# A conditioned attention and expert layer: how the first third of the w_ada product is loaded and computed

## The diff under test

The first 2048 columns of w_ada are loaded as eight tiles of 128 rows x 2048 columns (1 MB, runs of 8 KB), two to a slot, each with a semaphore of its own. TensorE computes them alone: the vector (one column of silu(c), repeated 32 times) is the stationary operand, the weights are the moving one, and the four groups of 512 columns go to four groups of 32 partitions of one PSUM bank. VectorE copies the bank, TensorE transposes it four times, and VectorE takes shift1 and scale1 from the columns. b_ada comes once, as float32, into 12 partitions; rows 4 to 11 start from it on VectorE, and their matmul with the bfloat16 parts is gone. VectorE's work on the rotary angles now stands before the copy. ScalarE's queue issues b_ada and the positions early, and the other small loads after `u_t`.

```diff
-FRONT = [("ada", 0), ("ada", 1), ("ada", 2), ("ada", 3), ("in", 1), ("in", 2), ("in", 3), ("ada", 4),
+FRONT = [("ada1", 0), ("ada1", 1), ("ada1", 2), ("ada1", 3), ("in", 1), ("in", 2), ("in", 3), ("ada", 4),
...
+        def ada1_source(k):
+            return w_ada[0][k * P:(k + 1) * P, 0:4 * HALF]
...
# SyncE
-            sp.wait_ge(raw_cleared, 1)
-            for m in range(3):
-                sp.dma_start(b_ada_raw[32 * m:32 * m + 12, :],
-                             b_ada[0].rearrange("(j n) -> j n", j=12)).then_inc(ld_b_ada, 16)
...
+                if u[0] == "ada1":
+                    for q in range(2):
+                        k = 2 * u[1] + q
+                        sp.dma_start(unit_view(u)[:, q, :], ada1_source(k)).then_inc(ada1_landed[k], 16)
+                    continue
...
# ScalarE
+            act.wait_ge(raw_cleared, 1)
+            act.dma_start(ada_bias[0:12, :], b_ada[0].rearrange("(j n) -> j n", j=12)).then_inc(ld_b_ada, 16)
+            act.dma_start(pos_i, positions.to_broadcast([P, S])).then_inc(ld_pos, 16)
...
-            act.dma_start(pos_i, positions.to_broadcast([P, S])).then_inc(ld_pos, 16)
+            act.wait_ge(ada_cols_ready, 1)
+            act.wait_ge(xn_t_done, 1)
+            for k in range(KT):
+                nc.scalar.activation(u_t[:, k, :], bank[k // 2][:, (k % 2) * S:(k % 2 + 1) * S], ACT.Identity,
+                                     bias=shift1[:, k:k + 1], scale=scale1[:, k:k + 1]).then_inc(u_t_ready, 1)
+
             act.dma_start(masks, mask_table.rearrange("p (g k n) -> p g k n", g=NG, k=2)).then_inc(ld_masks, 16)
...
             act.dma_start(b_router_sb, b_router).then_inc(ld_router, 16)
-
-
-            act.wait_ge(ada_cols_ready, 1)
-            act.wait_ge(xn_t_done, 1)
-            for k in range(KT):
-                nc.scalar.activation(u_t[:, k, :], bank[k // 2][:, (k % 2) * S:(k % 2 + 1) * S], ACT.Identity,
-                                     bias=shift1[:, k:k + 1], scale=scale1[:, k:k + 1]).then_inc(u_t_ready, 1)
...
# VectorE, ada(j) for j = 4 to 11
-                step(nc.vector.tensor_scalar(acc, w[:, 0, :], c_silu[:, 0:1], None, ALU.mult))
-                tiles = DVE_KT if j < 4 else KT
-                for k in range(1, tiles):
+                step(nc.vector.tensor_scalar(acc, ada_bias, ident[:, j:j + 1], None, ALU.mult))
+                for k in range(KT):
...
-            split(b_ada_raw, ada_parts[:, :])
-            for j in range(4):
-                ada(j)
-            dve.wait_ge(acc_read, 4)
-            for q in range(4):
-                nc.vector.tensor_copy(shift1[:, q:8:4], bank[4 + q][:, 0:2])
-                last = nc.vector.tensor_scalar(scale1[:, q:8:4], bank[4 + q][:, 2:4], 1.0, None, ALU.add)
-            last.then_inc(ada_cols_ready, 1)
...
+            dve.wait_ge(ada1_used, KT)
+            nc.vector.tensor_copy(ada1_rows, ADA_BANK[:, :]).then_inc(ada1_copied, 1)
+            dve.wait_ge(ada1_turned, 1)
+            cols = COL_BANK[:, :].rearrange("p (q g r) -> p g q r", q=4, g=4)[:, :, :, 0]
+            nc.vector.tensor_copy(shift1.rearrange("p (g q) -> p g q", g=2), cols[:, 0:2])
+            nc.vector.tensor_scalar(scale1.rearrange("p (g q) -> p g q", g=2), cols[:, 2:4], 1.0, None, ALU.add) \
+              .then_inc(ada_cols_ready, 1)
...
# TensorE
-            for j in range(4):
-                landed(pe, ("ada", j))
...
-                last.then_inc(acc_read, 1)
+            pe.wait_ge(ld_b_ada, 16)
+            for g in range(4):
+                nc.tensor.matmul(ADA_BANK[32 * g:32 * g + 32, :], ident[0:12, g:g + 1].to_broadcast([12, 32]),
+                                 ada_bias[0:12, :], start=True, stop=False)
+            for k in range(KT):
+                pe.wait_ge(ada1_landed[k], 16)
+                w = unit_view(("ada1", k // 2))[:, k % 2, :]
+                for g in range(4):
+                    last = nc.tensor.matmul(ADA_BANK[32 * g:32 * g + 32, :], c_silu[:, k:k + 1].to_broadcast([P, 32]),
+                                            w[:, g * HALF:(g + 1) * HALF], start=False, stop=k == KT - 1)
+                last.then_inc(ada1_used, 1)
+            pe.wait_ge(ada1_copied, 1)
+            for q in range(4):
+                last = nc.tensor.transpose(COL_BANK[:, q * P:(q + 1) * P], ada1_rows[:, q * P:(q + 1) * P], ident)
+            last.then_inc(ada1_turned, 1)
...
# TensorE, row(j) for j = 4 to 11
                 nc.tensor.matmul(dst[:, :], one.to_broadcast([P, P]), ada_acc[:, j % 2, :],
-                                 start=True, stop=False)
-                nc.tensor.matmul(dst[:, :], pick_rows[0:96, j:j + 1].to_broadcast([96, P]), ada_parts[:, :],
-                                 start=False, stop=True).then_inc(acc_read, 1)
+                                 start=True, stop=True).then_inc(acc_read, 1)
```

More of the change, by code:

```diff
@@ L51 @@
 TURNS = NE // BODY
-DVE_KT = 6
-FRONT = [("ada", 0), ("ada", 1), ("ada", 2), ("ada", 3), ("in", 1), ("in", 2), ("in", 3), ("ada", 4),
+ADA1 = 4
+FRONT = [("ada1", 0), ("ada1", 1), ("ada1", 2), ("ada1", 3), ("in", 1), ("in", 2), ("in", 3), ("ada", 4),
          ("in", 4), ("ada", 5), ("in", 5), ("ada", 6), ("in", 0), ("ada", 7), ("in", 6), ("ada", 8),
@@ L62 @@
 SLOT_OF = {u: n % FRONT_SLOTS for n, u in enumerate(FRONT)}
-TURN_OF = {u: n // FRONT_SLOTS + 1 for n, u in enumerate(FRONT)}
-FILLS = [sum(n % FRONT_SLOTS == s for n in range(len(FRONT))) if s < FRONT_SLOTS else 0 for s in range(SLOTS)]
+TURN_OF = {u: sum(m % FRONT_SLOTS == n % FRONT_SLOTS for m in range(ADA1, n + 1)) for n, u in enumerate(FRONT)}
+FILLS = [sum(n % FRONT_SLOTS == s for n in range(ADA1, len(FRONT))) if s < FRONT_SLOTS else 0 for s in range(SLOTS)]
 RING = [6, 7, 2, 3, 4, 5, 0, 1]
@@ L142, in layer_kernel @@
         bias_parts = sb("bias_parts", [96, 2, D], BF16)
-        ada_parts = sb("ada_parts", [96, HALF], BF16)
         router_w = sb("router_w", [P, KT + 1, NE])
@@ L177, in layer_kernel @@
         pool_w_sb = view(row_region, 3584, PG * P).rearrange("p (g d) -> p g d", g=PG)
-        b_ada_raw = view(feat_region, 0, HALF, parts=96)
+        ada_bias = view(row_region, 3072, HALF)
+        ada1_rows = view(acc_region, 0, HALF)
         c_col, c_silu, c_sig = small[:, 0:8], small[:, 8:16], small[:, 16:24]
@@ L190, in layer_kernel @@
         one_bf = small[:, 85:86].bitcast(BF16)
-        pick_rows = small[:, 86:102].bitcast(BF16)
         top_v = view(attn_region, 64, 16).rearrange("p (t k) -> p t k", t=NT)
@@ L237, in slot @@
             return ring[:, s * SLOT:(s + 1) * SLOT]
+        ADA_BANK, COL_BANK = bank[4], bank[5]
         def unit_view(u):
             s = slot(SLOT_OF[u])
+            if u[0] == "ada1":
+                return s.rearrange("p (k n) -> p k n", k=2)
             if u[0] in ("ada", "in"):
@@ L283, in layer_kernel @@
         raw_cleared = sem("raw_cleared")
-        pick_ready = sem("pick_ready")
+        ada1_landed = [sem(f"ada1_{k}_landed") for k in range(KT)]
+        ada1_used = sem("ada1_used")
+        ada1_copied = sem("ada1_copied")
+        ada1_turned = sem("ada1_turned")
         sig_c_ready = sem("sig_c_ready")
@@ L384, in _ @@
                 sp.dma_start(x_tok[:, t, :], x[0, t * P:(t + 1) * P, :]).then_inc(ld_x[t], 16)
-            sp.wait_ge(raw_cleared, 1)
-            for m in range(3):
-                sp.dma_start(b_ada_raw[32 * m:32 * m + 12, :],
-                             b_ada[0].rearrange("(j n) -> j n", j=12)).then_inc(ld_b_ada, 16)
             def wait_used(u):
-                if u[0] == "ada" and u[1] < 4:
-                    sp.wait_ge(acc_read, u[1] + 1)
+                if u[0] == "ada1":
+                    sp.wait_ge(ada1_used, 2 * u[1] + 2)
                 elif u[0] == "ada":
-                    sp.wait_ge(acc_ready, u[1] + 1)
+                    sp.wait_ge(acc_ready, u[1] - 3)
                 elif u[0] == "in":
@@ L466, in _ @@
             nc.scalar.activation(one_bf, one.to_broadcast([P, 2]), ACT.Copy)
-            nc.scalar.activation(pick_rows, const[:, C_PICK:C_PICK + NE], ACT.Copy).then_inc(pick_ready, 1)
+            act.wait_ge(raw_cleared, 1)
+            act.dma_start(ada_bias[0:12, :], b_ada[0].rearrange("(j n) -> j n", j=12)).then_inc(ld_b_ada, 16)
+            act.dma_start(pos_i, positions.to_broadcast([P, S])).then_inc(ld_pos, 16)
             for t in range(NT):
@@ L482, in _ @@
             act.dma_start(b_router_sb, b_router).then_inc(ld_router, 16)
-            act.wait_ge(ada_cols_ready, 1)
-            act.wait_ge(xn_t_done, 1)
-            for k in range(KT):
-                nc.scalar.activation(u_t[:, k, :], bank[k // 2][:, (k % 2) * S:(k % 2 + 1) * S], ACT.Identity,
-                                     bias=shift1[:, k:k + 1], scale=scale1[:, k:k + 1]).then_inc(u_t_ready, 1)
             def row(j, src=bank[5]):
-                act.wait_ge(acc_read, j + 1)
+                act.wait_ge(acc_read, j - 3)
                 r = j - 4
@@ L512, in job @@
                     if j == 0:
```

(33 more changed lines are left out.)

## The program it belongs to

```python
ada = jax.nn.silu(c) @ w_ada[l] + b_ada[l]
shift1, scale1, gate1, shift2, scale2, gate2 = jnp.split(ada[:, None, :], 6, axis=-1)
u = layer_norm(x) * (1.0 + scale1) + shift1
proj = u @ w_in[l]                       # 1024 x 4864
xp, q, k, v, g_p, g_a = jnp.split(proj, splits, axis=-1)
...                                      # pooling branch and dilated attention branch
mix = merged @ w_o[l]
x = layer_norm(DN_ALPHA * x + (1.0 + gate1) * mix, ln1_g[l], ln1_b[l])
u2 = layer_norm(x) * (1.0 + scale2) + shift2
ffn = moe_ffn(u2, ...)                   # top 4 of 32 experts, three 1024 x 1024 matrices each
x = layer_norm(DN_ALPHA * x + (1.0 + gate2) * ffn, ln2_g[l], ln2_b[l])
```

## Where the time went without the edit

| | |
|---|---|
| time, median of 3 (lowest to highest) | 1219.07 us (1218.62 to 1219.9) |
| the profiled execution: time, span | 1220.92 us, 1219.1 us |
| TensorE matmuls busy | 1111.9 us (91%) |
| VectorE, ScalarE busy | 316.3 us (26%), 157.2 us (13%) |
| mean DMA rate over the span | 379 GB/s |
| chain that ended last, by engine | TensorE 48%, DMA 47%, VectorE 2%, ScalarE 1% |
| granted TensorE clock, mean | 0.989 |

### Its profile

The page is one execution under the profiler, slowest core; times in us unless marked ns, Lnnn a source line. Parts: engine busy times, 40 slices in busy tenths (PEclk is TensorE's granted clock), DMA queues, the critical chain, the costliest instruction groups (busy, mean ns, idle before and its releaser), DMA issues.

```text
span 1219.1 us, 14886 instructions
## 1 busy us (share of the span) xinstructions
PE 1111.9 (91%) x6351; PEld 522.1 (43%) x6351; DVE 316.3 (26%) x584; ACT 157.2 (13%) x261; POOL 22.9 (2%) x30
## 2 busy tenths in 40 slices
PE   4899999998999999999999999999998899989995
PEld 4786887744343333333333333333333333333332
DVE  5557555275111112111111111111111111111113
ACT  1111243114011101100110011001100110011001
POOL 0000210002000000000000000000000000000000
PEclk9999999996999999999999999999999999999998
DMA  9957765656999999999999999999999999999993
GB/s 318 379 198 268 284 242 212 256 219 243 429 383 427 427 428 427 428 427 428 430 428 428 429 427 430 430 428 428 428 428 430 428 428 428 427 430 430 428 428 160
DMA packets 58166, 461.91 MB, mean 379 GB/s; under 512 B 6518, under 2 KB 8182, under 8 KB 33434
## 3 DMA queue, kind: packets, MB, share of 16 engines
q1 hardware_dynamic: 53896, 458.32, 90.7%
q10 hardware_dynamic: 4242, 3.19, 0.9%
HBM read 460.44 MB, written 1.05 MB: 379 GB/s over the span
## 4 chain that ended last, share of the span: by engine, by line
PE 48%; DMA 47%; DVE 2%; ACT 1%; SPq 1%; issue 0%; DVEq 0%
PE bank L1251 23%; DMA ring<-w_up 23%; DMA ring<-w_gate 22%; PE bank L1087 9%; PE bank L1277 3%; PE bank L1236 2%; DMA ring<-w_ada 2%; PE bank L1183 2%; PE bank L1169 2%; PE bank L1079 2%; PE bank L1271 1%; PE bank L1121 1%; SPq L405 1%; PE bank L1137 0%; PE bank L1064 0%; PE bank L1258 0%
## 5 line engine op out<-in xcount | busy, mean ns | idle before, releaser
L1251 PE MATMUL bank<-ring,feat_region 128*64 128x512 f32 x3040 | 679.0, 597 | 68.0 <-DMA ring<-w_up 44.2
L1251 PEld LDWEIGHTS bank<-ring,feat_region 128*64 128x64 f32 x3040 | 209.2, 137 | 512.6 <-issue 391.6
L1087 PE MATMUL bank<-feat_region,ring 128*128 128x256 f32 x512 | 116.3, 387 | 1.4 <-ACT feat_region L488 1.4
L1087 PEld LDWEIGHTS bank<-feat_region,ring 128*128 128x128 f32 x512 | 98.8, 194 | 19.7 <-issue 5.9
L915 DVE TENSOR_TENSOR gate_region<-bank,row_region 128x512 f32<-128x512 f32 x32 | 22.1, 692 | 313.2 <-PE bank L1251 313.2
L898 DVE TENSOR_SCALAR gate_region<-bank 128x512 f32<-128x512 f32 x32 | 22.1, 692 | 238.1 <-PE bank L1258 238.1
L631 ACT ACTIVATE ln_tok<-bank 128x256 f32<-128x256 f32 x32 | 12.3, 385 | 517.2 <-PE bank L1243 517.2
L910 DVE TENSOR_SCALAR acc_region<-bank 128x512 f32<-128x512 f32 x32 | 22.1, 691 | 209.5 <-PE bank L1258 209.5
L1277 PE MATMUL bank<-gate_region,ln_tok 64*128 64x512 f32 x264 | 65.6, 615 | 0.8 <-DVE gate_region L915 0.8
L1236 PEld LDWEIGHTS bank<-row_region,gate_region 128*128 128x128 bf16 x1584 | 56.3, 118 | 20.4 <-issue 20.1
L1236 PE MATMUL bank<-row_region,gate_region 128*128 128x64 bf16 x1584 | 59.9, 199 | 0.0
(11 more groups left out here) (190 smaller groups left out, 543.6 us busy)
## 6 DMA issues: line engine op xcount, KB each, us to landing
ring<-w_gate SPq DMA_DIRECT2D x64, 2048.0 KB, 32.1
ring<-w_down SPq DMA_DIRECT2D x64, 2048.0 KB, 35.4
ring<-w_up SPq DMA_DIRECT2D x62, 2048.0 KB, 35.2
ring<-w_ada SPq DMA_DIRECT2D x12, 2048.0 KB, 16.0
ring<-w_in SPq DMA_DIRECT2D x9, 2048.0 KB, 11.8
ring<-w_o SPq DMA_DIRECT2D x2, 2048.0 KB, 9.8
ring<-w_pool_out SPq DMA_DIRECT2D x1, 2048.0 KB, 9.7
row_region<-w_up SPq DMA_DIRECT2D x1, 1536.0 KB, 9.8
```

What stands on the lines that cost most here:

```text
L1087: last = nc.tensor.matmul(dst[:, q * S:(q + 1) * S], w[:, k, f * P:(f + 1) * P], u_t[:, k, :], start=k == 0, stop=k == KT - 1)
L1251: last = nc.tensor.matmul(dst[hf * CAP:(hf + 1) * CAP, :], lhs(k0 + k), tiles[k][:, hf * HALF:(hf + 1) * HALF], start=first and k == 0, st ...
```

## A guess before measuring

Loads at full DMA engines bound the start until the first w_in matmul, TensorE from there up to the experts: 1219.1 - 9.5 - 1.3 + 2 = 1210.3 us, range 1206 to 1216.5 us.

## On the chip

Faster: a run takes 1.2% less time than it did.

The changed kernel takes 1204.5 us (median of 4, 1203.8 to 1206.73), the kernel before 1219.49 us (median of 4, 1218.62 to 1220.51). The ratio is 0.9878, 95% interval 0.9866 to 0.989: 15.0 us faster. The profiled execution of the changed kernel took 1203.96 us, its span is 1202.1 us.

A forecast was written before the change was run, and what follows sets the result against it.

The forecast's parts named there:

- The first w_in matmul: Start of the projections: small loads out of the way, about 12 MB at 380 GB/s, start at 36 instead of 45.54 us.
- The tail behind w_ada: Between the last w_ada tile and the projections: shrinks from 7.1 to about 3 us, hidden behind the w_in tile.
- ScalarE's issues: Small loads issued after the scaled transpose hold ScalarE from about 35 to 50 us; TensorE wants its bank near 49: 2 us lost.
- The rival for a slower kernel: Early projections: ScalarE held 12 us longer, TensorE idle, some 3 us more at lower clock: about 1225 us; chance of slower 0.06.
- The lower clock after light work: Part of the slower case: after light work on w_ada and idling, TensorE loses some 3 us at a lower granted clock.
- The bias matmul of the rows: In the rows on the chain: a bias matmul of 0.22 us goes six times, 1.3 us gained.
- a pure shift: From the early projections up to the experts: TensorE sets the pace, weight tiles wait for free slots, everything just moves earlier.

## Looking back

### Why the prediction was wrong in size

**The main cause.** The changed kernel is 15.0 us faster (1219.49 to 1204.5 us, ratio 0.9878, interval 0.9866 to 0.989). 12.2 us of it are an earlier start of the w_in projections, at 33.30 instead of 45.54 us, and the largest part of that is the order of the loads: the masks, expert biases, pool and router weights, 1.57 MB, no longer stand ahead of the first w_in tile behind DMA engines that are full. With only these small loads put back ahead, the changed kernel's projections start at 40.46 us and it takes 1214.21 us. With runs of 2 KB instead of 8 KB alone, they start at 35.62 us and it takes 1206.99 us. With both undone, so that only the new computation remains, they start at 43.13 us and it takes 1214.88 us. Added up one on the other at a point in the projections that all these traces share (118.03 us before), the new computation gives 4.0 us, the order 7.8 us and the long runs 2.0 us, together the 13.8 us by which this point moved. These parts hold for this order of adding them; with the small loads still ahead, the long runs give 2.7 us there.

**The order alone is not enough.** The kernel before with only its small loads moved behind takes 1214.16 us, 5.5 us less at the start of the projections. The loads then come at 386 to 388 GB/s, but TensorE needs 5.22 us for each w_ada tile, is busy without a gap, and becomes the limit. The new computation, 2.4 us at the start of the projections by itself, is what lets the order give 7 to 8.

**The first w_in matmul: predicted 9.5 us earlier, measured 12.2.** This is the step that failed most, by 2.7 us. The mechanism was right: the DMA engines are full, the small loads leave the way, and the first w_in tile ends the wait. The size was not. I priced 12 to 13 MB at 380 GB/s, got 34 to 36.5 us, and then took 36, near the late end. It was 12.3 MB at a mean of 394 GB/s, and the tile landed at 33.26 us. The term that was mis-sized is the rate: 380 GB/s lies among the 355 to 386 of the kernel before, which loads w_ada in runs of 2 KB, and the sum gave the runs of 8 KB nothing. With runs of 2 KB and all else as changed, the first w_in matmul starts at 35.62 us, within 0.4 us of the 36 that I took; the long runs bring the other 2.3 us. By stretches, 2 KB runs gave 369 to 392 GB/s there and 8 KB runs 404 to 421.

**What the small loads cost.** I took only their bytes out of the sum, which is enough for a kernel that no longer has them ahead, but not to say what they cost. The kernel before fell to 327 GB/s from 22 to 30 us while they were under way. In the changed kernel, with the six expert bias loads alone put ahead, the rate fell to 303 GB/s from 22 to 30 us and the first w_in matmul came 5.3 us later, for 0.79 MB. Masks and pool weights, 0.66 MB into all 128 partitions, cost 1.9 us, and 130 KB of tiny packets 1.3 us. All the small loads put back together cost 7.2 us; 1.35 MB more were moved by then, 3.4 us at 394 GB/s, which is only about half. The three single costs add up to 8.5 us, so they are not parts of one sum.

On this the Trainium skill, "SBUF — State Buffer", Door 1: The DMA port swizzle, says that the DMA rate depends on how many of the 16 ports the partitions reach, and gives 189 GB/s for partitions 0 to 31 against 328 GB/s for all 128, at 1 MiB. The bias loads go to 32 partitions each; their bytes divided by the delay that they cause give 149 GB/s, against 338 for masks and pool weights, so the direction and the rough size agree, though these are delays of a full stream and not rates of one load. That the ports are the cause was not isolated here: the bias loads also read the same rows three times.

**The tail behind w_ada: predicted 7.1 to about 3 us, measured 3.3 us** (27.84 to 31.16 us), hidden behind the w_in tile with 2.1 us to spare. Right.

**ScalarE's issues: predicted 2 us lost, measured none.** I expected it to be held until 50 us while TensorE wanted the bank near 49. Its issues began at 31.19 us, where I had taken about 35, and ended at 45.45. They took 14.3 us in all, 15.5 before: the last one held it for 5.52 us instead of 10.21, but the router weights just ahead of it for 4.47 instead of 0.53. TensorE wanted the bank at 49.07 us and did not wait. That this agrees with my 49 is luck: the projections began 2.7 us sooner than I took, and their first group ran longer, 15.77 us, than the 13 that 36 and 49 leave for it. The rival for a slower kernel, an idle TensorE behind these issues, did not come about. The lower clock after light work did: TensorE ran only four transposes between 29.3 and 33.3 us, and the granted clock is 0.50, 1.2 GHz, from 35 to 38 us. The slow beginning of the projections still cost less than the one before (next point).

**The first projections: not in the sum, 1.2 us gained.** The first group of w_in matmuls took 16.92 us before and 15.77 us after; 13.81 us is what the same number takes later. Both kernels run its beginning slowly; why the changed one for a shorter time was not tested. In the changed kernel the granted clock shows it:

```profile
34.00:38.00 4.00, 4.00 (x13) 3.22 (x12) 0.00 (x0) 0.92 (x3) 0.00 (x0) 0.58 1.06 360
```

**The bias matmul of the rows: predicted 1.3 us, measured 1.3 us.** The kernels are 13.40 us apart at the first row on the chain (102.11 and 88.71 us) and 14.70 us apart after the last (217.30 and 202.60). Right.

**From there to the end: predicted a pure shift, and it was nearly one.** The medians differ by 15.0 us, 0.3 us more than the 14.70. In the two profiled executions the spans differ by 17.0 us. Their distance grows to 15.2 us at the first matmuls of the experts and to 17.4 behind them, as they take 9.28 us before and 7.09 us after:

```profile
292.65 9.28 PE bank L1251 x32
```

The granted clock was 0.54 from 278 to 299 us in the kernel before, and 0.50 from 268 to 277 us in the changed kernel. In the traces of the other kernels the same group took either 7.09 us or 9.27 to 9.46 us, whatever had been changed in them, the four executions of the changed kernel spread over 2.9 us, and the medians do not show this gain. So I do not count it to the change; why the clock differed there was not tested.

So the forecast of 8.8 us missed by 6.2 us: 2.7 us for the w_in tile, 2.0 for a ScalarE stall that was not there, 1.2 for the first projections, 0.3 in the rest. All errors had the same sign. For the ScalarE term and for the 36 within 34 to 36.5 us that is because I took the cautious end; the higher rate and the shorter first group were not in the sum at all, so that even the lower end of the range, 1206 us, lay above the 1204.5 measured.

### What to carry to other kernels

When a kernel starts behind full DMA engines, first ask what has to land before the first big matmul, and move all the rest behind it; and measure what loads into few partitions cost there, as the six of them cost 5.3 us here, where their bytes at the mean rate would be 2.0. Ask what longer runs do to the rate of a load that everything waits for. Ask also what the compute between the loads would allow if they came faster, since the order alone gave 5.5 us where the lighter computation let it give over 7. And sum the likeliest case of each term, not the safe one.

### What the runs showed of the hardware

- Rates at full engines by run length in the front part: 369 to 392 GB/s with 2 KB, 417 to 421 with 8 KB, and 404 in a stretch that mixes the two; the experts' 16 KB runs go at 426 to 430.
- Six loads of 128 KB into 32 partitions each take the whole stream down to 303 GB/s over 8 us, where it was 404 without small loads and 400 with masks and pool weights in their place, while the DMA share reads 1.01. The weights' own packets then take about 1.5 times as long per byte. A busy share of 1 does not say that the rate is at its best.
- The last small issue on ScalarE's queue, one row of 128 B, held the queue for 10.21 us before and 5.52 us after, at full DMA engines, where a bias load of 128 KB was issued in 0.44 us. What the issue waits for was not tested; with the small loads ahead in the changed kernel the last two issues took 8.96 and 7.97 us.
- The granted clock does not show every slow stretch. In the kernel before, the first w_in matmuls took up to 764 ns, twice the 379 of the later ones, and the clock reads 1.00 in each microsecond from 45 to 56:

```profile
L1087 PE MATMUL bank<-feat_region,ring x35: 379/379/764, 45.5 to 55.8; 128*128 128x256 f32 x35
```

(One line by source, 44 to 56 us: count, shortest, median and longest in ns, first and last start.) The changed kernel has the same on w_ada: the four column groups of a row block take 0.86 us until 24.4 us and 0.43 us after that, and the clock reads 1.00 in each microsecond from 15 to 26. What the reading of 1.00 means there stays open.
